# Attention: masks and biases over two pairs at a time in key order, normalisation behind the next mask

### What is the reference?

```python
def moba_attention(q, k, v, rel_bias):            # blocks of 256 keys, top 3 past blocks
    gate = einsum('bhsd,bhnd->bhsn', q, mean_of_k_per_block)   # future blocks: NEG
    _, sel = top_k(gate, 3)
    s_sel = q @ k[selected blocks] * scale + rel_bias[bucket(q_pos - k_pos)]
    s_own = q @ k[own block] * scale + rel_bias[bucket(dist_own)]   # causal
    probs = softmax(concatenate([s_sel, s_own]))
    return probs @ v
```

### Which lines change?

The far and near pairs are no longer interleaved: pairs come in key order. The eight PT tiles become one tensor, and for pairs below 4s + 2 VectorE multiplies pair m and m + 1 (m even) by routing in one instruction, and by bias in one more, once the exponentials of both are there. The last two pairs of a slot are handled singly as before. Both halves of the normalisation are queued behind the next pair's masking. The copy of the transposed slots and the halo steps come some pairs later.

```diff
@@ -819,7 +819,8 @@
         hsum = at("hsum", [128, 8], F32, 190048)
         hsb = at("hsb", [128, 8], BF16, 190080)
         hrec = at("hrec", [128, 8], F32, 190112)
-        PT = [at("PT%d" % i, [128, 1024], BF16, 191616 + 2048 * i) for i in range(8)]
+        PTr = at("PTr", [128, 8, 1024], BF16, 191616)
+        PT = [PTr[:, i, :] for i in range(8)]
 
         acc = pp[3][:].rearrange("p (b x) -> p b x", b=2)[:, :, 0:258].rearrange("p b (t d) -> p b t d", t=2)
 
@@ -848,14 +849,6 @@
                 k0 = 8 * s + 4
                 pairs.append((h, s, 4 * s + 2, ((k0, 0, 0), (k0 + 1, 512, 128)), True))
                 pairs.append((h, s, 4 * s + 3, ((k0 + 2, 0, 256), (k0 + 3, 256, 384)), True))
-
-                own_pairs = pairs[-(4 * s + 4):]
-                far = [x for x in own_pairs if not x[4]]
-                near = [x for x in own_pairs if x[4]]
-                mixed = []
-                for k, x in enumerate(near):
-                    mixed += far[len(far) * k // len(near):len(far) * (k + 1) // len(near)] + [x]
-                pairs[-(4 * s + 4):] = mixed
                 slot_first[len(pairs) - (4 * s + 4)] = 4 * h + s
                 bank6_end.add(max(m for m in range(len(pairs) - (4 * s + 4), len(pairs)) if pairs[m][2] < 4 * s + 3))
                 slot_end[len(pairs) - 1] = 4 * h + s
@@ -870,7 +863,10 @@
         dv_end, n_dv = [], 0
         for m in range(NP):
             h, s, n, tiles, near = pairs[m]
-            n_dv += (1 if s and n < 4 * s + 3 else 0) + (1 if near else 0)
+            if n >= 4 * s + 2:
+                n_dv += 2 if s and n == 4 * s + 2 else 1
+            elif n % 2 == 0:
+                n_dv += (1 if s else 0) + (1 if near else 0)
             dv_end.append(n_dv)
 
         steps, late, last_of = [], {}, {}
@@ -886,8 +882,8 @@
             while len(r_of) < min(m + 5, NP):
                 if len(ring) >= 3:
                     kind, k = ring[-3]
-                    ready = {"ex": k - 1, "hx": first_pair[min(k, NH - 1)] + 30, "hc": first_pair[min(k, NH - 1)] + 35,
-                             "tc": last_of.get(k, 0) + 4}[kind]
+                    ready = {"ex": k - 1, "hx": first_pair[min(k, NH - 1)] + 32, "hc": first_pair[min(k, NH - 1)] + 39,
+                             "tc": last_of.get(k, 0) + 5}[kind]
                     if ready > m:
                         return
                 j = len(r_of)
@@ -908,21 +904,21 @@
             steps.append(("un", m))
             if m in slot_end:
 
-                late.setdefault(m, []).append(("nr", slot_end[m], m, 0))
-                late.setdefault(min(m + 1, NP - 1), []).append(("nr", slot_end[m], m, 1))
+                for b in range(2):
+                    late.setdefault(min(m + 1, NP - 1), []).append(("nr", slot_end[m], m, b))
                 if s % 2:
                     late.setdefault(min(m + 3, NP - 1), []).append(("tp", slot_end[m] // 2))
-                    late.setdefault(min(m + 4, NP - 1), []).append(("tc", slot_end[m] // 2))
+                    late.setdefault(min(m + 5, NP - 1), []).append(("tc", slot_end[m] // 2))
                     last_of[slot_end[m] // 2] = m
                 if s:
                     steps.append(("rows", h, s))
             if k == 28:
                 steps.append(("hq", h, use("hx", h)))
-            if k == 30:
+            if k == 32:
                 steps.append(("hx", h))
-            if k == 33:
+            if k == 36:
                 steps.append(("hv", h, use("hc", h)))
-            if k == 35:
+            if k == 39:
                 steps.append(("hc", h))
             for st in late.pop(m, []):
                 if st[0] == "tp":
@@ -974,7 +970,7 @@
         def near_bias(h, x0):
 
             a = strip[h % 2][:, x0:x0 + 512]
-            return bass.AP(a.tensor, a.offset, [a.ap[0], [128, 2], [1, 512]])
+            return bass.AP(a.tensor, a.offset, [a.ap[0], [-256, 2], [128, 2], [1, 512]])
 
         def prog_sp():
             load_rows(0, 1)
@@ -1130,31 +1126,38 @@
                         dve.wait_ge(d_st[h % 2], 16 * (h // 2 + 1))
                     if m in slot_first and s:
                         dve.wait_ge(d_mr[s], 16 * (h + 1))
+
+                    if n < 4 * s + 2:
+                        if n % 2:
+                            continue
+
+                        dve.wait_ge(s_ex, ex_at[m + 1])
+                        P2 = PTr[:, m % 8:m % 8 + 2, :].rearrange("p n (a q) -> p n a q", a=2)
+                        if s:
+                            dve.tensor_tensor(out=P2, in0=P2,
+                                              in1=mrow[s][:, n:n + 2, :].unsqueeze(2).to_broadcast([128, 2, 2, 512]),
+                                              op=ALU.mult).then_inc(s_dv, 1)
+                            n_dv += 1
+                        if near:
+                            if s:
+                                dve.wait_ge(s_dv, n_dv)
+                            dve.tensor_tensor(out=P2, in0=P2, in1=near_bias(h, WS(s) - 128 * (2 * n + 1) + 384),
+                                              op=ALU.mult).then_inc(s_dv, 1)
+                            n_dv += 1
+                        continue
                     dve.wait_ge(s_ex, ex_at[m])
-
-                    if s and n < 4 * s + 2:
-                        dve.tensor_tensor(out=halves(P), in0=halves(P),
-                                          in1=mrow[s][:, n, :].unsqueeze(1).to_broadcast([128, 2, 512]),
-                                          op=ALU.mult).then_inc(s_dv, 1)
-                        n_dv += 1
-                    elif s and n == 4 * s + 2:
+                    if s and n == 4 * s + 2:
                         for o in (256, 640):
                             ins = dve.tensor_tensor(out=P[:, o:o + 256], in0=P[:, o:o + 256], in1=mrow[s][:, n, 256:512],
                                                     op=ALU.mult)
                         ins.then_inc(s_dv, 1)
                         n_dv += 1
-                    if s and near and n < 4 * s + 3:
                         dve.wait_ge(s_dv, n_dv)
-                    if near and n < 4 * s + 2:
-                        x0 = WS(s) - 128 * (2 * n + 1) + 384
-                        dve.tensor_tensor(out=halves(P), in0=halves(P), in1=near_bias(h, x0), op=ALU.mult).then_inc(s_dv, 1)
-                        n_dv += 1
-                    elif near:
-                        for kt, o, q0 in tiles:
-                            ins = dve.tensor_tensor(out=P[:, o:o + 512 - q0], in0=P[:, o:o + 512 - q0],
-                                                    in1=strip[h % 2][:, 384:896 - q0], op=ALU.mult)
-                        ins.then_inc(s_dv, 1)
-                        n_dv += 1
+                    for kt, o, q0 in tiles:
+                        ins = dve.tensor_tensor(out=P[:, o:o + 512 - q0], in0=P[:, o:o + 512 - q0],
+                                                in1=strip[h % 2][:, 384:896 - q0], op=ALU.mult)
+                    ins.then_inc(s_dv, 1)
+                    n_dv += 1
                 elif st[0] == "nr":
                     _, f, m, b = st
                     dve.wait_ge(s_pv, m + b)
```

### Where does the old version spend its time?

How to read it: one execution, slowest core, us unless ns; L and a number is a source line. 1 busy time by engine, 2 the same in 40 slices (tenths; PEclk the granted TensorE clock), 3 DMA queues, 4 the chain that set the end, 5 groups by cost and what they waited for, 6 DMA issues and landing times.

```text
span 3334.5 us, 55308 instructions; the slowest of 8 cores (3309.3 to 3334.5 us)
## 1 busy us (share of the span) xinstructions
PE 3157.5 (95%) x20347; PEld 1813.1 (54%) x20347; DVE 1391.6 (42%) x2201; ACT 1308.0 (39%) x2150; POOL 269.4 (8%) x427
## 2 busy tenths in 40 slices
PE   5999998998888889999999999999999999999999
PEld 2444443444555556666666665444466666665444
DVE  4344542544888864444444443100044444442000
ACT  4345341344888852234444444000044444441000
POOL 1123220000000003320000000000000000000000
PEclk9999999999999999999999999999999999999999
DMA  8453436021866535544334345667344444454664
GB/s 193 122 168 114 141 103 131 33 72 53 229 181 182 165 103 170 185 129 76 74 74 75 74 75 97 160 127 142 94 77 77 77 77 77 76 100 97 134 130 96
DMA packets 124085, 380.01 MB, mean 114 GB/s; under 512 B 15408, under 2 KB 65968, under 8 KB 105392
## 3 DMA queue, kind: packets, MB, share of 16 engines
q0 software_dynamic: 29792, 185.22, 29.3%
q1 hardware_dynamic: 94032, 191.26, 18.8%
HBM read 473.06 MB, written 67.51 MB: 162 GB/s over the span
## 4 chain that ended last, share of the span: by engine, by line
PE 84%; DMA 5%; DVE 5%; issue 3%; ACT 2%; SPq 1%; DVEq 0%; POOL 0%; ACTq 0%; POOLq 0%
PE pp L1422 36%; PE pp L1435 18%; PE pp L1399 6%; PE pp L531 5%; PE pp L523 5%; PE pp L555 3%; PE pp L1058 3%; PE pp L545 3%; DMA raw<-strip 2%; PE pp L1040 2%; DVE PT L1136 1%; DMA xr<-xT 1%; DMA wub<-w_up 1%; DVE PT L1150 1%; ACT PT L1102 1%
## 5 line engine op out<-in xcount | busy, mean ns | idle before, releaser
L1422 PE MATMUL pp<-H,wub 128*128 128x343 bf16 x8448 | 1243.0, 311 | 12.7 <-DMA wub<-w_up 11.0
L1422 PEld LDWEIGHTS pp<-H,wub 128*128 128x128 bf16 x8448 | 826.1, 98 | 429.4 <-issue 13.5
L1475 ACT ACTIVATE uy<-pp 128x343 f32<-128x343 f32 x528 | 241.5, 457 | 964.3 <-PE pp L1422 948.3
L1435 PE MATMUL pp<-gT,wdb 128*128 128x512 bf16 x2816 | 610.4, 380 | 5.2 <-DVE rt L1538 5.2
L1525 DVE SCALAR_TENSOR_TENSOR uy<-uy,sb_cw,uy 128x1024 f32<-128x1024 f32 x176 | 226.2, 1285 | 665.7 <-ACT uy L1477 665.7
L1435 PEld LDWEIGHTS pp<-gT,wdb 128*128 128x128 bf16 x2816 | 276.0, 98 | 339.1 <-issue 8.6
L1102 ACT ACTIVATE PT<-pp,sb_bias 128x1024 bf16<-128x1024 f32 (+1 forms) x320 | 312.4, 1056 | 62.9 <-PE pp L1040 62.3
L1477 ACT ACTIVATE uy<-pp,sb_cb,sb_cw 128x343 f32<-128x343 f32 x528 | 334.0, 633 | 0.0
L1538 DVE TENSOR_TENSOR rt<-pp,rt 128x512 f32<-128x512 f32 x64 | 44.2, 692 | 561.7 <-PE pp L1435 543.8
L1058 PE MATMUL pp<-vh,PT 128*128 128x129 bf16 x2368 | 196.4, 223 | 61.6 <-DVE rec L1163 33.3
L1058 PEld LDWEIGHTS pp<-vh,PT 128*128 128x128 bf16 x2368 | 155.0, 99 | 155.6 <-issue 123.5
(11 more groups left out here) (118 smaller groups left out, 2442.6 us busy)
## 6 DMA issues: line engine op xcount, KB each, us to landing
wub<-w_up POOLq DMA_DIRECT2D x88, 1024.0 KB, 8.7
wdb<-w_down POOLq DMA_DIRECT2D x32, 1408.0 KB, 11.2
xr<-xT SPq DMA_DIRECT2D x64, 512.0 KB, 8.7
xt<-xto SPq DMA_DIRECT2D x48, 343.0 KB, 3.3
x_s<-x1r POOLq DMA_DIRECT2D x24, 686.0 KB, 4.7
rt<-x_s SPq DMA_DIRECT2D x32, 514.5 KB, 5.6
out<-rt SPq DMA_DIRECT2D x32, 512.0 KB, 11.4
mrow<-mk_s SPq DMA_DIRECT2D x8, 1920.0 KB, 9.2
```

Of the source, the lines that this page charges most:

```text
L1422: ins = pe.matmul(ps[b][:, 0:CH], wub[x % 2][:, gv, dc, :], H[:, dc, CH * c:CH * c + CH], start=(dc == 0), stop=(dc == 15))
L1435: ins = pe.matmul(ps[6 + v % 2][:], wdb[y % 2][:, j, :], gT[:, j, 512 * c:512 * c + 512], start=(j == 0), stop=(j == NJ - 1))
L1475: act.activation(out=ub[i][gv][:, CH * c:CH * c + CH], in_=ps[b][:, 0:CH], func=AF.Copy).then_inc(s_ue, 1)
```

### What were the times without the change?

| | before |
|---|---|
| time, median of 3 runs | 3336.53 us (fastest 3334.11) |
| the profiled execution's own time | 3335.59 us |
| its span, slowest core | 3334.5 us (cores 3309.3 to 3334.5) |
| TensorE matmul busy | 3157.5 us (95%) |
| VectorE busy | 1391.6 us (42%) |
| ScalarE busy | 1308.0 us (39%) |
| stretch 840 to 900 us, in the attention: PE, DVE, ACT busy | 48.68, 49.47, 48.64 of 60.00 us |

### What was expected?

It took no engine as full in the attention, with only waits to win (65 us shown, about 75 over all heads). About 15 us regained at 31 boundaries less 4 us charged is net about 11 us less: 3325 us, 3300 to 3348.

### Did it help?

Change in run time: +1.2%.

The kernel became slower, by less than 2%: the ratio of its time to that of the kernel before is 1.012, with a 95% interval of 1.0102 to 1.0139. The profiled execution took 3379.39 us and another 3372.02, against 3335.59 us before. (The median of all four runs, 3444.57 us, has two in it in which one die had a granted clock of 0.85 or 0.94; the ratios and ranges here leave such runs out.)

The account below looks back on a forecast made before the run.

Parts of the forecast that it names:

- no engine is full in the attention: Attention stage: TensorE's value product held up 55.0 us and scores 10.1 us in 350 us; only these waits can be won.
- merging saves VectorE about 14 us of work: VectorE's masks: a double one about 1.2 us against 1.28 for two, some 0.08 us for each of 176 merged products.
- the normalisation behind the mask shortens the stop at a slot's end: Slot boundaries: TensorE's wait falls from about 1.25 us to 0.6 to 0.9; 31 boundaries give back about 15 us.
- key order only costs: End of each slot: all four bias pairs stand together ahead of the boundary; counted within the 4 us charged.
- the price of the tie: Even pairs wait for the next exponential and a double product, 2.4 us with bias; scores' lead just covers it; 4 us charged.
- strongest rival: Slot boundaries and bias pairs: late double products, waits 1.8 us or more and 0.5; stage +25 us, 3361 us; no separate chance.

### Why was the prediction wrong?

A pair is one block of 256 keys against a slot's 512 queries; for a bias pair (a near one) VectorE makes two products, by routing and by bias. The main cause of the slowdown is that two pairs were tied together: VectorE starts a pair's product only when the next pair's exponential is there, and TensorE may take the even pair only when the products of both are done. With all of the change but this tie and its double products, the kernel took 0.9919 of the time before; with them, 1.012. With the whole change and the tie kept, but with instructions of one pair, it took 1.0154. By the length of the attention stage: tie and double products +62.9 us, normalisation behind the mask -12.2 us, key order with the later halo steps -14.6 us, together +36 us. (The last two were measured with every pair multiplied by itself; beside double products neither gave anything back.)

The prediction was 3325 us, 3300 to 3348: 15 us gained at the slot boundaries less 4 us for the tie. The kernel took 3372 to 3379 us, slower by less than 2%.

- That no engine is full in the attention and that the time there is waits: right. In 60 us stretches from 840 to 1200 us TensorE, VectorE and ScalarE were busy 47 to 50 us before, and 42 to 47 after.
- That merging saves VectorE about 14 us of work: right in size (busy 1391.6 to 1377.2 us), and far less than the tie that it needs costs. The double product took 1222 ns; two single ones took 1.28 us end to end.
- That the normalisation behind the mask shortens the stop at a slot's end to 0.6 to 0.9 us: right for single products, where reciprocal and normalised product hold TensorE 8.8 + 10.3 = 19.1 us over 31 boundaries, 0.62 us each; moved alone there it gave back 12 us of the stage, near the 15 forecast. Wrong beside double products, which is what was built: 45.9 us, 1.48 us each. The likely reason is that what stands ahead of it there is 1.22 us long and itself waits for a later exponential.
- That key order only costs, as the bias pairs stand together: wrong with every pair by itself, where key order with the later halo steps gave back 14.6 us of the stage.
- The step that failed is the price of the tie. An even bias pair waits for its neighbour's exponential and two double products, 2.4 us, and the prediction said that "the scores run four pairs ahead, which just covers 2.4 us; I charge 4 us". The wait for the bias product rose by 44 us, from 15.0 to 59.2, and tie and double products cost 62.9 us of the stage.

  I compared the latency with the lead that ScalarE has in the best case, and took that lead as given. But the lead is itself made by TensorE, in the same queue: the scores of pair m + 5 stand behind the value product of pair m. For bias pairs the loop is value product (0.61 us), scores (0.59), exponential (1.11), and two double products (about 2.45), 4.8 us in all, and it comes round every four pairs instead of every five, as an even pair needs its neighbour's exponential: 1.19 us a pair, an estimate from those rows without any delay of a semaphore. Singly it is 0.61 + 0.59 + 1.11 + 1.3 over five pairs, 0.72 us. The kernel before passed a full pair each 1.32 us. So by this estimate the tie used up most of the slack, and a stop elsewhere, such as that at a slot's end, was no longer made good but came back, in the one boundary looked at in the timeline, as ScalarE idle 1.4 to 1.6 us, VectorE idle 0.9 us and TensorE idle 1.8 us in turn. That the tie costs is shown by the runs; that the lost lead is how it costs is worked out from these rows.
- The prediction's strongest rival came nearer: double products late behind the burst of bias pairs, 1.8 us or more at each slot boundary and 0.5 us at bias pairs, 25 us more for the stage and 3361 us. The way and the place were right, the sizes not: the stage grew by 36 us, a boundary cost 1.48 us, and the waits for the bias product were 1.26 us in the mean (59.2 us in 47) and reached 2.2. The burst isn't what it takes, either: with the bias pairs spread among the others the ratio was still 1.0085.

By the Trainium skill (Perfetto Trace Analysis, "Optimizing Scalar/DVE Operations"), larger instructions can raise throughput where the engine is saturated, and where ScalarE or VectorE isn't, but causes gaps on another engine, breaking instructions up may let work finish sooner. This case bears out the second half: VectorE was busy 49 of 60 us before, and products pair by pair in place of double ones took TensorE's waits for bias, reciprocal and normalised product from 105.1 to 50.6 us. But it is the earlier release that did it: smaller instructions with the tie kept were no faster (1.0154). No run here has a saturated VectorE, so none shows the first half.

### What carries over to other kernels?

Before two instructions of a producer are merged, ask what each consumer now waits for: the merge adds the second input's arrival and the second half's duration to the first half's latency, and takes one step off the lookahead. Compare loops, not engines: add up one turn from the consumer back to itself through its own in-order queue and divide it by the items in flight; where that nears the time per item (here an estimated 1.19 us against 1.32), a small saving on an engine that isn't full can cost more than it gives. And take a bundle of changes apart: here two of three parts were worth 27 us of the stage together without the third, and nothing beside it. So parts measured one way round needn't add up the other way.

### What did the runs show of the hardware?

- A bf16 product of 2048 columns took 1222 to 1225 ns and one of 1024 columns 684 to 692 ns, so about 150 ns of each don't grow with the columns (2 x 684 less 1222 is 146 ns, 2 x 691 less 1225 is 157); but two single ones queued back to back took only 1.28 us, less than 2 x 684 ns, so the next begins before the first has ended. Merging saves about 0.06 us a product, not 0.15. The Trainium skill (VectorE: DVE Perf Modes, on the fixed extra latency per instruction) states a fixed term of about 150 cycles; at its 0.96 GHz that is 156 ns, and the trace agrees.
- ScalarE's exponential of 1024 columns kept its duration (1120 ns before, 1114 after) whether VectorE was busy 49 or 43 of 60 us.
